# A wait for the constants and eight products of the identity at the head of TensorE's recurrence program

### What is the reference?

```python
proj = rms_norm(h_p, norm_gain[l]) @ w_in[l]
att, rcols, g_r = split_projection(proj)
o_a = chunk_band_attention(q, k, v, rel_pos_bias[l])
o_r, S_p = rwkv_branch(rcols, prev, zeros, g_r, *rw)
h_p = h_p + merge_out(o_a, g_a, o_r, w_out[l], h_p.dtype)

# in rwkv_branch
w = -softplus(-(w0 + tanh(wd) @ w_up)) - 0.5
decay = exp(-exp(w))
a = sigmoid(a0 + ad @ a_up)
kk = heads(k * k_k)
kk = kk * rsqrt(max(sum(kk * kk), 1e-24))
# in wkv_scan, per step
sa = einsum('bhij,bhj->bhi', S, -kk_t)
S = S * w_t + sa * (kk_t * a_t) + v_t * k_t
y = einsum('bhij,bhj->bhi', S, r_t)
```

### Which lines change?

TensorE's program of the recurrence phase begins with a wait for the load of the constants and eight float32 products of the 128 by 128 identity with itself into the first 128 columns of the gates' bank. Nothing reads them; the first gate product overwrites the bank.

```diff
@@ in rwkv_phase
         GATE_BLOCKS = (((1.1, 5), (3.2, 5), ...
+        WARM_UP = 8
         FIRST_SPLITS = (4, 5), (6, 7)
@@ at the end of TensorE's program
+            pe.wait_ge(shared.consts_loaded, 16)
+            for k in range(WARM_UP):
+                nc.tensor.matmul(ps_gate[:, 0:P], ident, ident, start=True, stop=True)
+
             tiles(pe, front, back, mix, gates=gates, first_gates=first_gates, out=out)
```

### Where does the old version spend its time?

The page is one execution under the profiler, slowest core; times in us unless marked ns, Lnnn a source line. Parts: engine busy times, 40 slices in busy tenths (PEclk is TensorE's granted clock), DMA queues, the critical chain, the costliest instruction groups (busy, mean ns, idle before and its releaser), DMA issues. The chain is left out here.

```text
span 1647.1 us, 46699 instructions
## 1 busy us (share of the span) xinstructions
PE 1584.8 (96%) x20178; PEld 1294.7 (79%) x20178; DVE 801.5 (49%) x1152; ACT 878.8 (53%) x1833; POOL 501.8 (30%) x355
## 2 busy tenths in 40 slices
PE   6999999999999899999988999999999996999999
PEld 5788888888888788899986877777877775777787
DVE  5344444444444531121236676676776676543432
ACT  6566666566655531122246777677777675223320
POOL 3432121212120022221232555465555455400000
PEclk9999999999999999999999999999999999999999
DMA  6322211122113534433353223233223235286642
GB/s 245 104 69 88 73 48 60 56 73 60 60 43 126 196 128 122 149 89 118 108 185 113 69 80 97 66 86 95 75 72 100 62 96 183 90 312 219 212 175 77
DMA packets 136301, 184.43 MB, mean 112 GB/s; under 512 B 59153, under 2 KB 88337, under 8 KB 135842
## 3 DMA queue, kind: packets, MB, share of 16 engines
q1 hardware_dynamic: 129186, 170.83, 32.4%
q10 hardware_dynamic: 6912, 10.62, 1.8%
HBM read 122.42 MB, written 59.55 MB: 110 GB/s over the span
## 5 line engine op out<-in xcount | busy, mean ns | idle before, releaser
L677 PE MATMUL a_ps_proj<-a_w_hi,a_x_hi 128*128 128x512 f32 x384 | 156.4, 407 | 0.0
L677 PE MATMUL a_ps_proj<-a_w_hi,a_x_lo 128*128 128x512 f32 x384 | 150.6, 392 | 0.0
L677 PE MATMUL a_ps_proj<-a_w_lo,a_x_hi 128*128 128x512 f32 x384 | 150.0, 391 | 0.0
L587 DVE SCALAR_TENSOR_TENSOR a_stage<-a_ps_s,a_new_bias 128x256 f32<-128x256 f32 x64 | 27.2, 424 | 239.1 <-PE a_ps_s L704 239.1
L2516 PE MATMUL r_ps_gate<-gate_w_hi,gate_x_hi 128*128 128x512 f32 x272 | 119.0, 437 | 5.5 <-PEq L66 3.4
L1181 DVE SCALAR_TENSOR_TENSOR j_out<-j_ps,j_rest,j_part 128x512 f32<-128x512 f32 (+2 forms) x45 | 29.0, 644 | 173.5 <-ACT j_last_cols L1125 129.2
L2516 PE MATMUL r_ps_gate<-gate_w_lo,gate_x_hi 128*128 128x512 f32 x272 | 111.3, 409 | 0.0
L362 POOL TENSOR_TENSOR a_xT<-a_xT,a_row 128x1024 f32<-128x1024 f32 x17 | 40.4, 2376 | 230.9 <-DMA a_row<-scratch_rstd 221.9
L470 ACT ACTIVATE a_stage<-a_stage,a_small 128x640 f32<-128x640 f32 (+4 forms) x128 | 95.8, 751 | 1.2 <-DVE a_small L595 1.2
L1055 POOL TENSOR_TENSOR j_v_prev<-j_v_prev,shift_x 128x512 f32<-128x512 f32 x17 | 23.2, 1366 | 227.8 <-DMA j_v_prev<-scratch_v_raw 214.8
L704 PEld LDWEIGHTS a_ps_s<-a_kT,a_qT 64*128 64x128 f32 x592 | 60.0, 186 | 33.1 <-issue 28.0
(11 more groups left out here) (412 smaller groups left out, 4667.5 us busy)
## 6 DMA issues: line engine op xcount, KB each, us to landing
a_xT<-in_x_T SPq DMA_DIRECT2D x17, 512.0 KB, 3.3
scratch_xT<-a_xT SPq DMA_DIRECT2D x17, 512.0 KB, 2.6
raw<-scratch_xT SPq DMA_DIRECT2D x17, 512.0 KB, 5.3
scratch_gates<-r_gate_out SPq DMA_DIRECT2D x34, 256.0 KB, 2.8
z_gate<-scratch_gates SPq DMA_DIRECT2D x17, 512.0 KB, 4.2
a_x<-in_x_prompt SPq DMA_DIRECT2D x16, 512.0 KB, 3.6
o_x<-in_x_prompt SPq DMA_DIRECT2D x14, 512.0 KB, 5.0
out_y_prompt<-o_y SPq DMA_DIRECT2D x14, 512.0 KB, 2.9
```

Of the source, the lines that this page charges most:

```text
L587: nc.vector.scalar_tensor_tensor(out=out[:, :, OLD:WIN], in0=ps_new, scalar=SCALE, in1=new_bias[:, 2 * c:2 * c + 2, :], op0=ALU.mult, op1= ...
L677: mm = nc.tensor.matmul(ps_proj[:], a[n % 2][:, k, :], w[:, k, g * AW:(g + 1) * AW], start=(k == 0 and i == 0), stop=(k == KT - 1 and i == 2))
```

### What were the times without the change?

| | us |
|---|---|
| time before, median of 3 runs | 1652.83 |
| lowest and highest of them | 1652.22, 1656.67 |
| the profiled execution's own time | 1648.92 |
| its span, first to last instruction | 1647.1 |
| TensorE busy in the span | 1584.8 (96%) |
| VectorE, ScalarE, GpSimd busy | 801.5, 878.8, 501.8 |

### Faster or slower?

The edit hardly moved the run time (+0.33%).

The kernel with the change took 1658.76 us (median of 14 runs), the kernel before 1652.59 us (14 runs): a ratio of 1.0033 with a 95% interval from 1.0021 to 1.0045, so 5.5 us slower (3.5 to 7.4); the two medians by themselves lie 6.2 us apart. The profiled execution has a span of 1654.6 us against 1647.1.

A forecast was written before the change was run, and what follows sets the result against it. The prediction took TensorE's in-order stream, without later slack, to feed the chain that sets the end. Late start 4.5 plus products 3.5, less 0.9, 0.8 and 1.0 given back, made 5.3 us: 1658.1 us, between 1654.0 and 1661.5.

The forecast's parts named there:

- slower by over 0.3%: Whole kernel: the case of a time more than 0.3% above the kernel before, given a chance of 0.55.
- The constants were to land at about 859.0 us: TensorE's opening of the recurrence: load issued at 852.29 us takes 6.7 us, so the start moves 4.5 us later.
- The clock was to stay low: Eight products at TensorE's opening: 8 us of idle time should leave the clock low; cost taken as 3.5 us.
- the forecast's own prices: Eight products, priced from the four low-rank pairs: 2.3 us at the full clock, 4.1 us at the lower level.
- The low-rank products were to run at the full clock: Low-rank products behind the eight products: they may run at the full clock, giving back 0.9 us.
- The gate products behind them: Gate products behind the low-rank products: they may also run at the full clock, giving back about 0.8 us.
- Idle time in the opening: Opening, where TensorE is busy 2.64 of 5 us from 880 to 885 us: idle time may swallow 1 us.
- The way to the other side: Opening: products lift the clock, waits absorb the rest, time stays near 1654 us; within 0.3% had chance 0.41.
- the sum: Opening, on the path that sets the end: 4.5 + 3.5 - 0.9 - 0.8 - 1.0 = 5.3 us later.
- The sign: Whole kernel: the change was to make it slower, 5.3 us later by the sum.

### Why was the prediction right?

The forecast was 1658.1 us, between 1654.0 and 1661.5, with slower by over 0.3% as the likeliest case. Measured were 1658.76 us and a ratio of 1.0033 (1.0021 to 1.0045).

The main cause: the wait for the constants' load, put ahead of the low-rank products in TensorE's in-order stream, together with the eight products that it pushes to the low clock. Against one mark, VectorE's last operation of the shift projection, it opens the stream 4.52 us later, and behind the 7.94 us of idle time TensorE stands at 1.2 GHz, so that the eight products cost 3.43 us. Both stand ahead of the chain of sigmoids, scan and key norms, which gives back 1.11 us, and ScalarE's copy of the first gates comes 6.84 us later. What ties this delay to the time is a series of kernels, each with the delay of that copy in its one trace and the change of the time by its ratio:

| kernel | first gates' copy later by, us | time, us (95% interval) |
|---|---|---|
| wait and products behind the low-rank products | 0.01 | -0.8 (-3.6 to 2.2) |
| products alone, at the head | 0.45 | -1.0 (-4.1 to 2.2) |
| wait alone, at the head | 3.38 | 2.5 (-0.7 to 5.8) |
| the change | 6.84 | 5.5 (3.5 to 7.4) |
| the change with 40 products | 14.09 | 14.6 (9.9 to 19) |

The products without the wait, and wait and products in a later place, are clear of the loss of the change. The wait alone is not clear of zero, nor of the whole loss: how the loss divides between the wait and the products is read from the traces and not from the times. Of the 6.84 us, the late opening is 4.52; the products' 3.43 less the 1.11 given back are the other 2.3. (Against the kernel with the wait alone, whose chain itself ran partly at 1.2 GHz, the products cost a net 1.8 us.)

Point by point:

- The constants were to land at about 859.0 us, so that TensorE opens 4.5 us later. It opened 4.52 us later against the mark. Right, though the landing varies: with the wait alone the opening was 2.87 us later.
- The clock was to stay low after 8 us of idle time, so that the products cost 3.5 us. They took 3.43 us. The low level is right, but that the number fits is in part luck: the forecast's own prices were 4.1 us at the low level and 2.3 at the full one, and 3.5 lay between them. All eight ran at 0.50, and at that level they were cheaper than forecast; without the wait the same eight took 1.78 us at the full clock. The forecast's price, read from other products of the kernel, was too high at either level.
- The low-rank products were to run at the full clock and give 0.9 us back: 2.04 us before, 1.16 after. Right.
- The gate products behind them were to give back 0.8 us. This step is wrong in its effect. They do end sooner, but then TensorE waits for the matrix of ones of the head sums, which VectorE makes behind the scan: 1.54 us of idle time instead of 0.95. From the first gate product to the copy 9.88 us went by instead of 10.99, so 1.1 us came back in all, where 1.7 were expected.
- Idle time in the opening was to swallow 1 us. Wrong: the delay was 6.84 us at the first copy of the gates and 6.79 at the second, 15 us on. The waits there are for engines and transfers that came later by as much; the window around the longest of them holds 2.63 us of work in 5 after the change and 2.64 before.
- The way to the other side, that a lifted clock and the waits absorb the rest and the time stays near 1654 us, did not come. The products ran at 1.2 GHz themselves, the clock behind them fell again (0.85 from 875 to 880 us), and the waits absorbed next to nothing.

So the opening lost 6.8 us where the sum had 5.3, and the measured 5.5 us (3.5 to 7.4) cannot tell the two apart. The sign and the rough size are earned; the hit to within a microsecond is luck. In the one pair of traces the delay was 5.90 us at the start of the output phase and 8.67 at the end, because that phase opened at 1.2 GHz after the change and at 2.4 before, behind the same 3.00 us of idle time. That step need not be the change's: with 40 products, behind the same wait, the output phase ran at 2.4 GHz and added nothing, and with the products alone, whose time shows no loss, it added 1.6 us.

Is the loss the clock's, by later falls? Over 29 runs of the kernel before, those beside the other four kernels, the time goes with the mean granted clock: an estimate from them is 1.2 us more for each 0.001 less. Averaged over all runs the clock was 0.990 for the kernel before (these 29) and for the change, 0.988 with the wait alone, and 0.989 with 40 products. So the 14.6 us of the 40 products are not the clock's, but the 2.5 us of the wait alone could be by their size. For the 14 runs of the kernel before that stand beside the change no clock is on record, so that a part of the 5.5 us may be the clock's; how large it is stays open.

The Trainium skill, page "TensorE: Matmul & The Clock Gate", section "HAM oscillation — how this bites in real kernels", describes how a wait for a transfer between bursts of matmuls lets the clock fall, so that the next burst starts at the low level. The traces agree: eight products took 3.43 us behind the wait for the load and 1.78 without it.

### What carries over to other kernels?

Dummy products that are to hold the clock need operands that are already there, so that they can begin at once: a wait for a late load makes the idle time longer, and the products then run at the low level in front of the real work. In an in-order stream ask first what stands behind the new instructions; here the same eight took 3.43 us ahead of the chain's first products, behind the wait, of which a net 1.8 us reached the first gates (against the trace with the wait alone), and no cost showed in the time where the stream was waiting anyway. Products that began at once, on operands already there, cost next to nothing, but no gain showed either: -1.0 us (-4.1 to 2.2). Later idle times that hung on the same chain gave nothing back.

### What did the runs show of the hardware that was not expected?

With eight short products at the old starting time, behind 3.27 us of idle time, the granted clock stayed at 1.00 from 854 to 860 us, where it was 0.72 without them. Without them the first gate product, behind 3.42 us of idle time, still took 0.47 us, as at the full clock, and the low-rank products 1.4 us later ran at 0.52: the fall came behind the start of the work. The products took away this first fall only: from 870 to 875 us the clock was 0.75 with them and 0.79 without.

Before the output phase TensorE was idle for 2.99 to 3.02 us in all six traces, and the clock came out of it in three ways. It was at 0.50 from the first product on in the change and with the wait alone, and by its end that phase had added 2.8 and 2.9 us to the delay against the kernel before. It fell within the first 2 us with the products alone and with wait and products in the later place, which added 1.6 us each. It stayed at 1.00 in the kernel before and with 40 products, which added nothing. Differences of that size between single runs of these kernels need no cause in the change.
